# A hybrid mixer and expert-retrieval layer: other groups of token blocks, and finer steps of TensorE and ScalarE

## The chip, the cores and the metric

The kernel runs on one core of a Trainium2 chip. The metric is the device time of one execution in microseconds (us), from the first to the last instruction and what little lies around them. Engines of the core: TensorE (PE; its weight loads are PEld), VectorE (DVE), ScalarE (ACT), GpSimd (POOL), SyncE (SP, which here only issues transfers), and 16 DMA engines that all queues share.

## The reference, cut

One layer over 1024 prompt tokens and 32 sample tokens (8 sequences of 4), width 1024, all float32. First a token mixer, then an expert retrieval with 8 heads.

```python
h = rmsnorm(x, g1) * (1 + sc1) + sh1
proj = h @ w_in + b_in                       # 1024 -> 3 x 512: hp, cv, cg
pool_out = (wsum(hp, windows 2,4,8,16) / cnt - hp) @ w_pool * pool_scale
glu = cv * sigmoid(cg)
conv_out = silu(layernorm(causal depthwise conv(glu, width 31) + conv_b))
x = x + gt1 * (concat(pool_out, conv_out) @ w_out + b_out)
h = rmsnorm(x, g2) * (1 + sc2) + sh2
q = (h @ w_query).reshape(n, 8, 2, 128)
s = einsum('nhpk,hpmk->nhpm', q, sub_keys)   # 128 scores for each half key
sv, si = top_k(s, 16)                        # then top 16 of the 16 x 16 sums
eid, gate = ids of the 16 experts, softmax of their sums
a = einsum('phkd,pd->phk', u_table[eid], h)
out = einsum('phk,phkd->pd', gelu(a) * gate, v_table[eid])
y = rmsnorm(x + gt2 * out, g_final)
```

Each token needs 8 x 16 = 128 rows of `u_table` and 128 rows of `v_table`, 4 KB each.

## The kernel before

**Blocks and slots.** The prompt is cut into 8 blocks of 128 tokens (0 to 7); the samples are block 8 (`SB`). After a start-up that runs block 0 through mixer and queries, a main loop has 9 rounds of `NCH` = 32 slots. In a slot of round p, POOL issues 4 gathers of 128 u rows for block p (L647) and 4 gathers of 128 v rows for block p-1 (L659, none in round 0), DVE forms 4 dot products of gathered u rows with h2 (`chunk`, L1128), and PE adds 4 gathered v tiles, weighted, into two PSUM banks (`tokens`, L1450). Both kinds of gather land in rings of 6 buffers: POOL issues u and v gathers in one fixed order, and a gather waits until DVE (or PE) has used the buffer six gathers back. So either engine can hold up both streams. Round 8 has 8 slots of u for the samples; then only v gathers are left. Below, a place in the loop is written round.slot, as 1.22.

**The other work** is that of the blocks that come next: mixer (norm, projection, convolution, pooling, layernorm, output projection), second norm, queries, scores, and the choice of experts. It is done group by group (`GROUPS`), so that a group shares one load of the nine weight tiles of 2 MB (`w_in` x3, `w_out` x2, `w_query` x4; two places, tile i+2 is loaded when tile i has been used). `lay_out` spreads a list of steps for each group over the slots from `SPAN[g]`, in proportion to costs in `COST` and `COST_BLOCK`, with least distances (`gap`). Every engine walks the same table; within a slot it does its part of the main loop first, then that slot's steps in order. DVE does the steps of a slot one slot later (`DVE_LAG`).

**The steps that matter here.** `in` is the projection of one of 12 column blocks (L1288). `conv` is half of a channel group: 31 products with diagonal matrices (L1304, for the samples another 31 in L1306) that ACT makes just ahead, 8 buffers (`dring`, L689). `pool` is L1321. `out` is the whole output projection of one block (18 matmuls of 512 columns, L1360, L1362), `norm` the second norm on DVE, `turn2` its transposition on PE. `q` is one part of four of a block's queries (L1379, 32 matmuls), `s` its scores (L1389). Then DVE takes the top 16 in six pieces (`top`): piece 0 first copies the scores out of PSUM (L1070), piece 5 finds the expert numbers and then normalises the softmax (L1101), for which it waits for ACT's exponential (L781), which stands in ACT's queue at the slot of piece 5. One part of one block, six pieces, is called a top below; there are four for each block.

**Slots of the groups before:** groups {1,2}: mixer 0.0 to 0.18, queries and tops 0.19 to 0.30, and three tops of block 0 in 0.0 to 0.14; {3,4}: mixer 0.31 to 2.5, tops 2.6 to 2.29; {5,6}: mixer 2.31 to 4.5, tops 4.6 to 4.29; {7,8}: mixer 4.31 to 6.2, tops 6.3 to 6.26. In rounds 1, 3 and 5 the mixer's `in`, `conv` and `pool` lie in slots 3 to 20 (6 to 16 in round 5).

**The samples' modulation.** When block 7 has been normed, SP issues 64 small loads (`sample_mod2`, L433), for which the norm of the samples (`norm` of block 8) waits. In SP's queue they stand before the load of the next round's h2 (`h2_load`, L488), which DVE needs for its first dot product of a round.

## Time and profile before

| | us |
|---|---|
| median of 3 runs | 3988.16 |
| lowest, highest | 3987.86, 4014.05 |
| the profiled execution: its time | 3998.91 |
| the profiled execution: its span | 3996.9 |

The span is 3996.9 us, TensorE's mean granted clock 0.771 of 2.4 GHz. The DMA engines moved 1267.9 MB, a mean of 317 GB/s. A windows view gives, for a stretch of time, the busy time of each engine and the number of its instructions in it, the granted clock (1.0 is 2.4 GHz, 0.5 is 1.2 GHz), the share of time in which the 16 DMA engines were busy, and GB/s. A matmul in float32 leaves two records, so that `x32` in such a view are 16 matmuls of the program. A waits view tells how long an engine sat idle before an instruction, and what ended it.

### The profile page before, as it was taken

The numbers are of one execution on the slowest core, as the hardware profiler recorded it, in microseconds if no ns is written. First come the engines' busy times: TensorE is split into PE (matmuls) and PEld (weight loads), VectorE is DVE, ScalarE is ACT, GpSimd is POOL, SyncE is SP. The second block draws the span as 40 slices with busy tenths as digits, with TensorE's granted clock in tenths as the row PEclk, the third lists the DMA queues.
The fourth block names the chain that finished last, engine by engine and source line by source line (L and its number), as shares of the span: only waits on it lengthen the run. The fifth ranks groups of instructions, "written<-read, shape, count | busy, mean of one in ns | idle before, by whom it ended". The sixth has DMA issues, their size and how long they took to land.

```text
span 3996.9 us, 33455 instructions
## 1 busy us (share of the span) xinstructions
PE 2387.9 (60%) x11133; PEld 1230.3 (31%) x11133; DVE 2094.4 (52%) x4808; ACT 432.3 (11%) x1090; POOL 2310.9 (58%) x2213
## 2 busy tenths in 40 slices
PE   6848442387656664686556555876366644554565
PEld 6637242154212331353123212661023311111111
DVE  0254788633445787344548885324368764444301
ACT  5114100112000000031000001220000000000000
POOL 0032432565675577666756776446566677767654
PEclk8869676698877776898777877877678766666798
DMA  9674744798999899999999999859899889999998
GB/s 307 203 256 148 244 168 151 263 391 304 340 372 374 327 351 356 350 388 344 346 363 349 362 362 361 309 190 345 320 341 348 308 315 388 364 376 365 351 323 268
DMA packets 383071, 1267.90 MB, mean 317 GB/s; under 512 B 36618, under 2 KB 45474, under 8 KB 382885
## 3 DMA queue, kind: packets, MB, share of 16 engines
q0 software_dynamic: 304128, 1107.43, 74.2%
q1 hardware_dynamic: 78773, 158.34, 11.3%
q8 instruction: 89, 1.46, 0.1%
q14 instruction: 81, 0.66, 0.0%
HBM read 1251.51 MB, written 14.72 MB: 317 GB/s over the span
## 4 chain that ended last, share of the span: by engine, by line
PE 27%; POOL 23%; DMA 16%; issue 11%; DVE 11%; another core or an unknown queue 5%; SPq 3%; ACT 2%; DVEq 2%; POOLq 0%; ACTq 0%
DMA v_ring<-in_v_table_dram,eidt 12%; POOL v_ring L659 11%; POOL u_ring L647 11%; PE bank L1450 9%; PE bank L1304 5%; DVE u_ring L1128 4%; PE bank L1362 3%; PE bank L1288 3%; PE bank L1379 3%; DMA u_ring<-in_u_table_dram,eid 3%; SPq L433 2%; PE bank L1321 1%; DVE work L1035 1%; DVEq L1041 1%
## 5 line engine op out<-in xcount | busy, mean ns | idle before, releaser
L1450 PE MATMUL bank<-v_ring,act_x 128*32 128x512 f32 x4224 | 1238.2, 823 | 1045.0 <-DMA v_ring<-in_v_table_dram,eidt 946.6
L1128 DVE CUSTOM_DVE_ANT_0 u_ring<-u_ring,h 128x1024 f32<-128x1024 f32 x1056 | 1272.4, 1225 | 1116.5 <-DMA u_ring<-in_u_table_dram,eid 911.3
L647 POOL DMA_INDIRECT u_ring<-in_u_table_dram,eid x1024 | 1144.6, 1118 | 870.1 <-DVE dot L1128 370.2
L659 POOL DMA_INDIRECT v_ring<-in_v_table_dram,eidt x1056 | 1126.3, 1067 | 788.1 <-PE bank L1450 460.0
L1450 PEld LDWEIGHTS bank<-v_ring,act_x 128*32 128x32 f32 x4224 | 273.6, 136 | 1904.4 <-issue 1877.7
L1379 PE MATMUL bank<-hbuf,wring 128*128 128x128 f32 x2240 | 301.9, 296 | 47.0 <-issue 43.9
L1379 PEld LDWEIGHTS bank<-hbuf,wring 128*128 128x128 f32 x2240 | 287.7, 209 | 82.4 <-issue 81.9
L1304 PE MATMUL bank<-zc,dring 128*128 128x256 f32 (+1 forms) x1024 | 257.7, 395 | 45.4 <-ACT dring L689 30.6
L1304 PEld LDWEIGHTS bank<-zc,dring 128*128 128x128 f32 x1024 | 200.8, 213 | 93.1 <-issue 53.1
L1288 PE MATMUL bank<-hbuf,wring 128*128 128x256 f32 (+2 forms) x896 | 183.5, 366 | 42.2 <-ACT hbuf L702 31.5
L1288 PEld LDWEIGHTS bank<-hbuf,wring 128*128 128x128 f32 x896 | 159.1, 203 | 73.4 <-issue 51.6
L689 ACT ACTIVATE dring<-ident,cw 128x128 f32<-128x128 f32 x512 | 161.3, 390 | 167.7 <-PE bank L1304 73.0
L1151 DVE TENSOR_TENSOR scratch<-bank,mod 128x512 f32<-128x512 f32 x18 | 11.6, 686 | 216.4 <-PE bank L1450 215.1
L1362 PE MATMUL bank<-wring,mixt 128*128 128x512 f32 (+1 forms) x272 | 124.7, 612 | 0.0
L1389 PE MATMUL bank<-keyt,qt 128*128 128x128 f32 x288 | 52.0, 336 | 120.0 <-DVE s_sb L1070 104.1
L791 ACT ACTIVATE dot<-dot 128x32 f32<-128x32 f32 x33 | 7.5, 229 | 816.1 <-DVE dot L1128 634.5
L1389 PEld LDWEIGHTS bank<-keyt,qt 128*128 128x128 f32 x288 | 44.4, 236 | 145.7 <-issue 132.6
L1128 DVE DVE_READ_ACCUMULATOR2_ANT dot<- 128x1 f32 x1056 | 86.4, 82 | 0.0
L781 ACT ACTIVATE gate<-gate 128x32 f32<-128x32 f32 x36 | 8.3, 229 | 648.9 <-DVEq L1090 522.1
L772 ACT ACTIVATE qt<-bank 128x512 f32<-128x512 f32 x36 | 21.4, 594 | 472.9 <-PE bank L1379 319.5
L1362 PEld LDWEIGHTS bank<-wring,mixt 128*128 128x128 f32 (+1 forms) x272 | 49.1, 186 | 75.9 <-issue 75.9
L1321 PE MATMUL bank<-zp,wpw 128*128 128x256 f32 (+1 forms) x300 | 62.5, 355 | 6.2 <-issue 6.1
(198 smaller groups left out, 1611.4 us busy)
## 6 DMA issues: line engine op xcount, KB each, us to landing
wring<-in_w_query_dram SPq DMA_DIRECT2D x19, 2048.0 KB
wring<-in_w_in_dram SPq DMA_DIRECT2D x14, 2048.0 KB
wring<-in_w_out_dram SPq DMA_DIRECT2D x9, 2048.0 KB
v_ring<-in_v_table_dram,eidt POOLq DMA_INDIRECT x1056
wring<-in_w_ada_dram SPq DMA_DIRECT2D x8, 2048.0 KB
u_ring<-in_u_table_dram,eid POOLq DMA_INDIRECT x1024
xr<-in_x_prompt_dram SPq DMA_DIRECT2D x16, 512.0 KB
v_ring<-in_w_ada_dram SPq DMA_DIRECT2D x4, 2048.0 KB
```

The source lines that it names most:

```text
L433: sp.dma_start(out.rearrange("p (n j c) -> p n j c", n=2, j=4), src.unsqueeze(0).broadcast_to([count, 2, 4, P])).then_inc(ready, 16)
L647: pool.indirect_dma_start(u_ring[:, n % NU], None, u_table[0], bass.IndirectOffsetOnAxis(ap=col, axis=0)).then_inc(u_in[n % NU], 16)
L659: pool.indirect_dma_start(v_ring[:, n % NV], None, v_table[0], bass.IndirectOffsetOnAxis(ap=eidt[:, b % RING, t:t + 1], axis=0)).then_inc( ...
L689: last = act.activation(diag_at(g, c, j), ident[:, :], ACT.Copy, scale=cw[:, j, c:c + 1])
L1128: dve.tensor_tensor_reduce(u_ring[:, n % NU], u_ring[:, n % NU], h2[:, b % 2], 1.0, 0.0, ALU.mult, ALU.add, dot[:, b % 2, k:k + 1]).then_i ...
L1288: last = pe.matmul(ps[PROJ[c]][:, 0:n], w[:, k, c * P:(c + 1) * P], h1t[:, k, 0:n], start=(k == 0), stop=(k == KC - 1))
L1304: last = pe.matmul(ps[2 + c % 2][:, 0:np], diag_at(g, c, j), zc[:, c, j:j + np], start=(j == 0), stop=(j == CK - 1))
L1321: last = pe.matmul(ps[4 + c % 2][:, 0:np], m, zp[:, c, PS - i:PS - i + np], start=(n == 0), stop=(n == w))
L1362: last = pe.matmul(bank, mixt[:, k, t0:t0 + n], w[h][:, k, :], start=False, stop=(k == KC - 1))
L1379: last = pe.matmul(ps[4 + i % 2][:, a * P:(a + 1) * P], w[:, k, a * P:(a + 1) * P], h[:, k, :], start=(k == 0), stop=(k == KC - 1))
L1389: last = pe.matmul(ps[7][:, a * P:(a + 1) * P], qt[:, a, :], keyt[:, part * 4 + a, :], start=True, stop=True)
L1450: last = pe.matmul(acc[h][j * S:(j + 1) * S, :], act_x[:, i % 2, j, a:a + S], v_ring[:, n % NV, h * HALF:(h + 1) * HALF], start=(c == 0), ...
```

## The change

Groups become {0}, {1}, {2,3}, {4,5}, {6,7,8}. The slots follow from `SPAN` and from new costs: {1}: mixer 0.0 to 0.18, tops 0.19 to 0.30 (and three tops of block 0 in 0.0 to 0.14); {2,3}: mixer 0.31 to 1.20, all of it in one round, with `in`, `conv` and `pool` in 1.3 to 1.7 and the eight tops in 1.22 to 1.28; {4,5}: mixer 1.31 to 3.7 (`in` to `pool` in 2.3 to 2.19), eight tops in 3.9 to 3.27; {6,7,8}: mixer 3.31 to 5.13 (`in` to `pool` in 4.8 to 4.20), eight tops of blocks 6 and 7 in 5.15 to 5.27; the four tops of the samples alone in 5.31 to 7.10.

- `conv` steps are quarters instead of halves of a channel group, `out` steps quarters of a block's output projection, `q` steps halves of a part; the largest `pool` is split in two.
- Scores go to `s_sb` with two buffers, copied by ACT (`take_scores`) at the step `s`; DVE no longer copies them.
- The exponential (`exp`) and the normalisation (`nrm`) are steps of their own behind the top they belong to.
- The samples' queries are computed with 32 columns instead of 128 (`qs`), one for each part next to block 7's, and kept in `qts`; only the score matmuls are made in four copies.
- `act_x` is filled at slots 0, 1, 10, 18 instead of 0, 8, 16, 24.
- The samples' norm stands in 5.10, that of block 7 in 5.4 (before 6.0 and 5.22). The mixer's working buffers overlap in another way, so that their size falls.

```diff
-GROUPS = [[0], [1, 2], [3, 4], [5, 6], [7, SB]]
+GROUPS = [[0], [1], [2, 3], [4, 5], [6, 7, SB]]
-SPAN = [(0, NCH - 1), (0, NCH - 1), (NCH - 1, 3 * NCH - 2), (3 * NCH - 1, 5 * NCH - 2), (5 * NCH - 1, 7 * NCH - 2)]
+SPAN = [None, (0, NCH - 1), (NCH - 1, 2 * NCH - 1), (2 * NCH - 1, 4 * NCH - 2), (4 * NCH - 1, 6 * NCH - 2)]
...
+    for i, x in enumerate(todo):
+        more, was = todo[i + 1:i + 2], todo[i - 1:i]
+        out += [st for m in more for st in query(*m)] + [("top", *x, 0)] + [("s", *m) for m in more]
+        out += [("exp", *w) for w in was] + [("top", *x, 1), ("top", *x, 2)] + [("nrm", *w) for w in was]
+        out += [("turn", w[1]) for w in was if w[0] == PARTS - 1] + [("top", *x, 3), ("top", *x, 4), ("top", *x, 5)]
...
-    out += [("conv", g, c, h) for c in range(G) for h in range(2)]
-    out += [("pool", g, c) for c in range(G)]
+    out += [("conv", g, c, i) for c in range(G) for i in range(4)]
+    out += [("pool", g, c, 0) for c in range(G)] + [("pool", g, G - 1, 1)]
...
-COST_BLOCK = {"in": 1.9, "conv": 3.6, "pool": 1.9}
+COST_BLOCK = {"in": 1.7, "conv": 1.9, "pool": 1.4}
...
-        s_sb = sb("s_sb", [P, 4, NKEY])
+        s_sb = sb("s_sb", [P, 2, 4, NKEY])
...
+        SPREAD_AT = (0, 1, 10, 18)
...
+            def take_scores(part, b):
+                i = query_no(part, b)
+                act.wait_ge(s_ps, i + 1)
+                if i >= PARTS + 2:
+                    act.wait_ge(s_used, i - 1)
+                act.activation(s_at(part, b), ps[7][:, :].rearrange("p (a m) -> p a m", a=4), ACT.Copy).then_inc(s_taken, 1)
...
                 if i == 0:
-                    if b:
-                        dve.wait_ge(s_ps, n + 1)
-                        dve.tensor_copy(s_sb[:, :, :], ps[7][:, :].rearrange("p (a m) -> p a m", a=4)).then_inc(s_taken, 1)
-                        dve.drain()
-                    else:
-                        dve.wait_ge(s_taken, n + 1)
+                    dve.wait_ge(s_taken, n + 1)
                     key_top(part, b, 0)
...
                     dve.drain().then_inc(found, 1)
-                    dve.wait_ge(exp_ready, n + 1)
-                    dve.tensor_reduce(fsum[:, 0:2], g, AX, ALU.add)
...
+            def normalise(part, b):
+                g = gate[:, b % RING, 2 * part:2 * part + 2, :]
+                dve.wait_ge(exp_ready, query_no(part, b) + 1)
+                dve.tensor_reduce(fsum[:, 0:2], g, AX, ALU.add)
...
-                        elif kind == "top" and step[3] == PIECES - 1:
-                            softmax(*step[1:3])
+                        elif kind == "s":
+                            take_scores(*step[1:])
+                        elif kind == "exp":
+                            softmax(*step[1:])
...
-                            convolve(step[1], step[2], NQ // 2 * step[3], NQ // 2 * (step[3] + 1))
+                            convolve(step[1], step[2], 2 * step[3], 2 * step[3] + 2)
...
-                            mix(step[1])
+                            mix(step[1], step[2] // 2, step[2] % 2 * 4)
```

**What moves on PE in round 1.** Before, the projection of blocks 3 and 4 stood there, a slot's token products (L1450) between every one or two of its column blocks:

```order
L1288 MATMUL bank<-hbuf,wring 128x256 x16
L1450 MATMUL bank<-v_ring,act_x 32x512 x8
L1288 MATMUL bank<-hbuf,wring 128x256 x8
L1450 MATMUL bank<-v_ring,act_x 32x512 x8
L1288 MATMUL bank<-hbuf,wring 128x256 x16
L1450 MATMUL bank<-v_ring,act_x 32x512 x8
L1288 MATMUL bank<-hbuf,wring 128x256 x16
L1450 MATMUL bank<-v_ring,act_x 32x512 x8
```

With the change the same stretch of round 1 (line numbers of the changed kernel: tokens L1522, projection L1333, convolution L1349) holds the projection and the convolution of blocks 2 and 3:

```order
L1333 MATMUL bank<-hbuf,wring 128x256 x56
L1522 MATMUL bank<-v_ring,act_x 32x512 x8
L1333 MATMUL bank<-hbuf,wring 128x256 x40
L1349 MATMUL bank<-zc,dring 128x256 x8
L1522 MATMUL bank<-v_ring,act_x 32x512 x8
L1349 MATMUL bank<-zc,dring 128x256 x54
L1522 MATMUL bank<-v_ring,act_x 32x512 x8
L1349 MATMUL bank<-zc,dring 128x256 x47
L1522 MATMUL bank<-v_ring,act_x 32x512 x8
```

Between two slots' token products there stood 8 or 16 matmuls before, and there stand 47 to 56 now.

**Queries on PE.** Before, those of a full group (q L1379, s L1389), here in round 2 for blocks 3 and 4:

```order
L1379 MATMUL bank<-hbuf,wring 128x128 x32
L1450 MATMUL bank<-v_ring,act_x 32x512 x8
L1389 MATMUL bank<-keyt,qt 128x128 x4
L1450 MATMUL bank<-v_ring,act_x 32x512 x8
L1379 MATMUL bank<-hbuf,wring 128x128 x32
L1450 MATMUL bank<-v_ring,act_x 32x512 x16
```

And those of blocks 2 and 3 in round 1 of the changed kernel (q L1432, s L1457):

```order
L1432 MATMUL bank<-hbuf,wring 128x128 x32
L1457 MATMUL bank<-keyt,qt 128x128 x4
L1432 MATMUL bank<-hbuf,wring 128x128 x32
L1522 MATMUL bank<-v_ring,act_x 32x512 x8
L1457 MATMUL bank<-keyt,qt 128x128 x4
L1432 MATMUL bank<-hbuf,wring 128x128 x32
L1457 MATMUL bank<-keyt,qt 128x128 x4
L1522 MATMUL bank<-v_ring,act_x 32x512 x8
```

Four to eight token products (one or two slots) went with one query part before; now one slot goes with more than one part.

**Exponentials on ACT in round 0.** Before, the one of block 0's part 2 (L781) stood behind every diagonal matrix (L689) and all four convolution results (L727) of the group:

```order
L689 ACTIVATE dring<-ident,cw 128x128 x31
L727 ACTIVATE mixt<-bank,par 128x256
L689 ACTIVATE dring<-ident,cw 128x128 x31
L727 ACTIVATE mixt<-bank,par 128x256
L736 ACTIVATE mixt<-bank,par 128x256
L781 ACT_TABLE_LOAD
L781 ACTIVATE gate<-gate 128x32
```

Now (exponential L824, diagonal matrices L724, square root of the layernorm L782, silu L788) it stands between two steps of the layernorm, and DVE asks for it two slots later:

```order
L782 ACTIVATE hbuf<-bank,eps_c 128x128
L824 ACT_TABLE_LOAD
L824 ACTIVATE gate<-gate 128x32
L788 ACT_TABLE_LOAD
L788 ACTIVATE mixt<-mixt,par 128x128 x4
```

## Rows read from the trace of the kernel before

**Rows 1.** Windows, one stretch for each round: length, PE, PEld, DVE, ACT, POOL, clock, DMA, GB/s

```profile
210.90:732.30 521.40, 244.31 (x1207) 202.08 (x1207) 371.18 (x1027) 84.33 (x208) 173.30 (x127) 0.73 0.53 182
732.30:1140.80 408.50, 280.23 (x1089) 140.96 (x1089) 171.69 (x280) 65.73 (x179) 273.50 (x259) 0.83 0.92 349
1140.80:1567.00 426.20, 253.36 (x1145) 115.67 (x1143) 313.33 (x813) 23.00 (x41) 285.88 (x256) 0.74 0.94 355
1567.00:1969.60 402.60, 275.52 (x1089) 139.10 (x1087) 177.32 (x287) 64.74 (x179) 273.75 (x256) 0.85 0.94 357
1969.60:2391.60 422.00, 246.50 (x1147) 113.26 (x1145) 313.50 (x814) 21.72 (x40) 283.75 (x256) 0.78 0.95 358
2391.60:2893.50 501.90, 317.89 (x1467) 178.56 (x1463) 183.34 (x310) 68.47 (x191) 283.71 (x261) 0.73 0.83 308
2893.50:3311.60 418.10, 243.44 (x1113) 116.62 (x1115) 309.30 (x816) 24.08 (x42) 277.80 (x252) 0.74 0.88 328
3311.60:3678.70 367.10, 186.24 (x515) 40.01 (x512) 163.88 (x268) 4.76 (x12) 263.16 (x257) 0.67 0.97 370
3678.70:3996.90 318.20, 179.65 (x649) 41.62 (x645) 55.90 (x91) 6.70 (x14) 183.44 (x187) 0.84 0.89 319
```

**Rows 2.** Windows of seven stretches inside rounds, same columns

```profile
210.90:330.90 120.00, 60.52 (x268) 52.30 (x269) 84.99 (x219) 22.58 (x60) 52.34 (x40) 0.74 0.78 273
330.90:397.30 66.40, 58.50 (x266) 49.35 (x264) 10.41 (x25) 35.70 (x105) 5.86 (x4) 1.00 0.16 54
506.20:727.40 221.20, 67.84 (x462) 66.12 (x461) 191.78 (x618) 10.70 (x20) 57.02 (x43) 0.65 0.42 146
769.90:1015.70 245.80, 188.94 (x796) 114.02 (x793) 95.13 (x156) 51.43 (x152) 159.15 (x151) 0.88 0.92 352
2486.50:2686.20 199.70, 161.93 (x952) 132.90 (x955) 51.78 (x89) 51.20 (x159) 85.69 (x81) 0.75 0.67 251
1065.20:1086.70 21.50, 20.92 (x66) 7.56 (x62) 8.70 (x14) 0.00 (x0) 11.58 (x12) 1.00 0.82 312
3348.00:3378.00 30.00, 15.48 (x48) 3.64 (x46) 14.66 (x24) 0.00 (x0) 23.11 (x23) 0.67 1.02 407
```

**Rows 3.** Waits between 330 and 400 us, and over the whole span (last row)

```profile
DVE fsum L1101 <- ACT gate L781: 43.7, 1, 43.7
DVE mixt L990 <- PE bank L1336: 11.4, 1, 11.4
...
DVE u_ring L1128 <- DMA h<-h_scratch: 28.7, 1, 28.7
```

**Rows 4.** The chain that ended last, pieces of it: start us, us, what

```profile
49.01 24.36 PE bank L1288 x192
77.00 7.12 PE bank L1304 x62
...
272.49 43.68 PE bank L1288 x192
317.98 13.64 PE bank L1304 x62
...
378.83 14.70 PE bank L1321 x68
...
1067.38 7.06 PE bank L1362 x16
```

**Rows 5.** Groups by line: busy us, mean ns, idle before

```profile
L1450 PE MATMUL bank<-v_ring,act_x 128*32 128x512 f32 x4224 | 1238.2, 823 | 1045.0 <-DMA v_ring<-in_v_table_dram,eidt 946.6 <-issue 77.6 <-ACT act_x L812 16.0
...
L1070 DVE COPY s_sb<-bank 128x512 f32<-128x512 f32 x32 | 22.1, 692 | 5.2 <-PE bank L1389 2.5 <-issue 0.4
```

**Rows 6.** SP's 64 loads of the samples' modulation (2700 to 2900 us): ns min/median/max

```profile
L433 SPq DMA_DIRECT2D mod<-mod_scratch x64: 305/1314/3375, 2785.7 to 2882.0; - x64
```

**Rows 7.** PE's timeline in round 2: start us, us, instruction

```profile
1157.50 5.40 PE L1450 MATMUL bank<-v_ring,act_x 128*32 128x512 f32 x16 [4.10 <-DMA v_ring<-in_v_table_dram,eidt]
...
1179.06 1.94 PE L1450 MATMUL bank<-v_ring,act_x 128*32 128x512 f32 x16
```

230 lines of the change are left out of this document (142 added, 88 removed).

## Prediction

> **What bounds the kernel now.** I read the windows round by round first [rows 1]. The reader should see that no engine is busy throughout, and that the rounds differ. Round 7 (3311.6 to 3678.7 us) has only gathers and no group's work: 367.1 us with the DMA engines busy 0.97 of it. Three of its slots in a row take 30.0 us at 407 GB/s, DMA share 1.02 [rows 2]. So a slot costs 10 us when only gathers count and 11.5 us (367.1 / 32) on the mean of a round. Rounds 1 to 4 lie at 402 to 426 us with shares of 0.92 to 0.95: that is nearly the same floor plus the weight tiles (9 x 2.1 MB / 407 GB/s, 46 us for a group, spread over two rounds). Two rounds are far off. Round 0 takes 521.4 us at a share of 0.53 and DVE busy 371 us. Round 5 takes 501.9 us at 0.83. A round's transfers can only be hidden if the slots stay near 11 us; so the question for each group is how much DVE or PE time stands in one slot beyond that.
>
> Inside round 0 there are two kinds of loss [rows 2]. From 506.2 to 727.4 us DVE is busy 191.8 of 221.2: it works through 48 pieces, eight tops, and ten slots' dot products. And between 330.9 and 397.3 us DVE is busy 10.4 us of 66.4 while PE at full clock (1.00) works off the mixer of two blocks. The waits view says what DVE stands in front of: 43.7 us for an exponential that sits behind ACT's diagonal matrices, then 11.4 us for the mean on PE [rows 3].
>
> **Unit prices.** A slot's four dot products cost DVE 14.66 / 3 = 4.9 us busy [rows 2], 5.1 with gaps. A top then is (221.2 - 10 x 5.1) / 8 = 21.3 us. The change takes the copy out of PSUM from it, 0.69 us and its drain [rows 5], and DVE no longer has it: 20.4 us. PE's mixer of two blocks is 43.7 us (in) + 4 x 13.64 and some waiting (conv), 58, + 14.7 (pool) = 119 us with small rests at full clock; of one block 24.4 + 4 x 7.1 + 8 = 61 us [rows 4], but ACT's diagonals hold the convolution, so I take 80. An output projection is two times 7.06 and their bias matmuls, 16 us; in one slot it makes that slot 21.5 us long instead of 11.5 [rows 2, 4].
>
> **Round 0, group {1} instead of {1,2}.** DVE: 32 x 5.1 = 163, seven tops (three of block 0, four of block 1) 7 x 20.4 = 143, one block's norms, GLU, layernorm and residual 18: 324 us. Above that, the slow beginning stays: its ten slots took 120.0 us at DVE 85.0 busy [rows 2], some 24 us of standing after gaps, with the weight tiles in the DMA. The wait for the mean shrinks, because PE's mixer is 40 us shorter and DVE's seven slots before it are not much shorter: 12 us. The wait for the exponential goes, since it has a step of its own. For two smaller ones (output projection, last scores) 19 us. Sum 379 us, against 521.4: **-142 us**.
>
> **Round 1, group {2,3} in one round.** Five slots (1.3 to 1.7) hold the 119 us of PE's mixer, plus five slots' token products at 1.94 us at full clock [rows 7]: 129 us, where five slots of gathers would be 57. Slots 1.22 to 1.28 hold eight tops: 8 x 20.4 + 7 x 5.1 = 199 us, where seven slots would be 80. The other 20 slots: 20 x 11.5 = 230, two output projections in whole slots 2 x 10 = 20, less 18 because after each crowded stretch the two rings of six are full (12 gathers are 15 us, twice, of which I count a part). Sum 560 us against 408.5: **+151 us**. The weight tiles of the group are hidden in the crowded slots, where the DMA engines are free. This is the price of the change: eight tops that lay over 22 slots of round 2, hidden, now stand in seven.
>
> **Rounds 2 and 3, group {4,5}**, are what {3,4} and {5,6} were in rounds 1 to 4. Round 2 like round 3 before (402.6), with the output projection in quarters over three slots: with tokens and quarters a slot needs 10 to 14 us of PE, so I count 6 us saved, 397. Round 3 like round 4 before (422.0), but the tops in 19 slots instead of 22: DVE 19 x 5.1 + 163 = 260, a few us over DMA in the same slots; the other output projection -6: 424. Together 821, against 426.2 + 402.6 = 829 for rounds 2 and 3 before: **-8 us**.
>
> **Rounds 4 and 5, group {6,7,8}.** The samples share the work of two blocks instead of one. In 2486.5 to 2686.2 us the old group {7,8} needed 161.9 us of PE in 199.7 at clock 0.75 [rows 2], for products of 128 and 32 columns with a weight load each. With 256 and 32 columns they need about 100 us at full clock, the projection 48, tokens 13 x 2 to 5: I take 220 us for slots 4.8 to 4.20 (DMA alone: 150), and 19 x 11.5 + 5 for the others: 445. Round 5: 18 slots at 11.5 = 207, three slots with two output projections +12, DVE in the 14 slots of tops 14 x 5.1 + 163 = 234, with PE's samples' queries about 240. One wait is moved: the 64 loads take 2882.0 - 2785.7 + 1 = 97 us of SP's queue [rows 6], and DVE's first dot of round 6 stood 28.7 us for an h2 load queued behind them [rows 3]. They now start after norm of block 7 (5.4), and the samples' norm (5.10) asks for them six slots, 68 us, later: DVE stands about 31 us in front of it, less what the rings hold. I take 20. Sum 479. Together 924, against 502 + 422 = 924 for rounds 4 and 5: nothing.
>
> **Rounds 6 and 7.** Only the samples' four tops are left, one piece in every other slot, 4.9 + 3.4 us of DVE in an 11.5 us slot: hidden. Both rounds are like round 7 before, 371 each = 742, against 418.1 + 367.1 = 785: **-43 us**.
>
> **Sum.** Rounds 0 to 7 before: 3467.8 [rows 1]. After: 379 + 560 + 821 + 924 + 742 = 3426. That is -42; PE stood 16.0 us in all in front of a filling of `act_x` [rows 5], which is now ordered six or more slots early, and of which I count 10: -52. The tail of 318 us and the start-up are as before. Against the profiled execution's own 3998.9 us that is 3947. Its time lies 10.7 us above the median of the three runs, so the median comes to 3988 - 52 = **3936 us**. The unknowns: round 0 +-20, round 1 +-40 (PE's and DVE's stretches could overlap the gathers more, or wait for each other), {6,7,8} +-30.
>
> **A clock that falls between short pieces.** In round 7, where PE does eight token products and waits, the granted clock is 0.67, and such a set takes 5.40 us; directly behind an output projection it takes 1.94 [rows 1, 7]: engine busy before, 2.4 GHz; idle before, 1.2 GHz. Cutting the output projections into 20 quarters for blocks 4 to 8 puts them between such waits. If they ran at the lower level, each would take 8 instead of 4 us beside 5.4 us of tokens, 13.5 us for a slot with one quarter, and 20 for two; then the quarters save nothing (24 us back) and fine convolution steps in rounds 2 and 4 lose about 1 us in each of 30 slots: 3936 + 55 = 3990. The Trainium skill, "TensorE: Matmul & The Clock Gate", section "HAM oscillation — how this bites in real kernels", has this mechanism: work shorter than the wait for its data starts cold every time. By that rule the time would be 3990 us; this trace agrees where PE has tokens alone, but shows 0.88 from 769.9 to 1015.7 us, where half steps of the convolution lie between tokens [rows 2].
>
> **The rivals.**
> - *Crowding waits for itself* (about 3985): in 1.22 to 1.28 each query part must pass PE (32 matmuls of 128 columns, which is the 7.12 us of 31 such [rows 4], or 14 us at half clock, with 5 us of tokens), ACT, PE, ACT before DVE's 20.4 + 5 us for a top are over. If PE stays at 0.65, as from 506 to 727 us [rows 2], the chain is about as long as DVE's work, and a wait of 5 us a top and some in round 3 and 5 makes +50. Against it: two score buffers.
> - *Slower* (about 4040): the mixer in 1.3 to 1.7 runs at the lower clock because each product waits for a diagonal matrix and each slot for v rows. 119 us then become up to 238. Above +100 us in round 1 the change loses more than round 0 gives. Against it: the same work in round 0 ran at 1.00 [rows 2].
> - *The samples' group is nearly hidden* (about 3875): if 288 columns bring the clock to 1.0 and the gathers run beside it, 4.8 to 4.20 take 160 us instead of 220.
>
> **How the numbers follow.** Forecast 0.52 (3895 to 3975), crowding 0.15, cold quarters 0.10, slower 0.10, samples hidden 0.13. 3936 is that of the first. The range 3865 to 4010 leaves out half of the slower case, part of the last, and little else. A measurement of this kernel tells some 1% (40 us) from no change. Faster by more than that: 0.13 and 0.7 of the first, 0.50. Slower by more: 0.09. Within: 0.41.
>
> **What would show it.** Round 0 ends near 590 us instead of 732, without DVE's wait for L824's exponential; round 1 lasts about 560 us, with DVE over 90% busy for some 200 us at its end and PE for 130 us near its start; rounds 6 and 7 are at 370. The forecast is wrong if round 1 lasts over 600 us, if DVE stands over 40 us in front of the samples' norm, or if rounds 2 to 5 move by more than 30 us.

## The result, and the profile after it

In twenty runs of each kernel on one chip the changed kernel has a median of 4021.6 us (4001.5 to 4044.8) and the kernel before 3992.2 us (3954.8 to 4033.5). The ratio is 1.0093, with a 95% interval of 1.0072 to 1.0114: the change makes the kernel 0.9% slower. The forecast was 3936 us, 1.3% faster, with a range of 3865 to 4010, so it was wrong in direction and in size. The profiled execution of the changed kernel has a span of 4018.5 us, that of before 3996.9.

Windows of the changed kernel, one row for each round (the columns are those of [rows 1]):

```profile
211.00:579.50 368.50, 136.92 (x866) 115.96 (x866) 286.28 (x746) 75.11 (x191) 169.40 (x127) 0.70 0.71 250
579.50:1169.70 590.20, 364.10 (x1719) 221.10 (x1719) 318.39 (x821) 86.21 (x215) 282.57 (x259) 0.80 0.73 268
1169.70:1568.90 399.20, 277.83 (x1087) 139.90 (x1087) 177.23 (x287) 65.96 (x180) 271.92 (x257) 0.84 0.95 361
1568.90:2013.60 444.70, 261.49 (x1145) 123.59 (x1143) 309.24 (x806) 26.18 (x48) 283.84 (x257) 0.76 0.91 339
2013.60:2456.40 442.80, 313.87 (x1431) 178.73 (x1427) 183.39 (x309) 71.72 (x196) 268.86 (x257) 0.84 0.88 327
2456.40:2962.70 506.30, 307.19 (x1475) 167.73 (x1473) 315.79 (x814) 26.34 (x52) 283.64 (x257) 0.74 0.81 293
2962.70:3333.80 371.10, 182.84 (x611) 43.14 (x609) 212.79 (x454) 14.47 (x24) 265.96 (x256) 0.70 0.97 366
3333.80:3704.20 370.40, 180.85 (x532) 40.39 (x530) 185.48 (x352) 11.53 (x21) 272.35 (x257) 0.70 0.98 367
```

Against [rows 1], rounds 0, 2 and 6 are shorter by 153, 27 and 47 us; rounds 1, 3 and 4 are longer by 182, 42 and 21; rounds 5 and 7 are longer by less than 5. That sums to +25 us, and the tail is 4 us shorter, so the span is 21.6 us longer. The price and the gain are both where the prediction put them. What it had wrong is the balance between them.

| round | 0 | 1 | 2 | 3 | 4 | 5 | 6 | 7 | sum |
|---|---|---|---|---|---|---|---|---|---|
| before | 521.4 | 408.5 | 426.2 | 402.6 | 422.0 | 501.9 | 418.1 | 367.1 | 3467.8 |
| forecast | 379 | 560 | 397 | 424 | 445 | 479 | 371 | 371 | 3426 |
| after | 368.5 | 590.2 | 399.2 | 444.7 | 442.8 | 506.3 | 371.1 | 370.4 | 3493.2 |

Three rounds make the miss: round 1 by 30 us, round 3 by 21, round 5 by 27. Five stretches of the changed kernel show them, same columns: PE's mixer of {2,3} (slots 1.3 to 1.9), the eight crowded tops (1.23 to 1.29), the query stretch of {4,5} (3.10 to 3.28), PE's mixer of {6,7,samples} and the query stretch of {6,7} (5.16 to 5.28):

```profile
619.80:778.30 158.50, 137.59 (x634) 105.12 (x636) 37.07 (x62) 54.26 (x154) 55.81 (x55) 0.95 0.61 221
946.40:1150.60 204.20, 107.77 (x691) 77.86 (x691) 172.06 (x582) 15.14 (x28) 68.46 (x61) 0.74 0.60 207
1701.00:1982.30 281.30, 171.42 (x852) 95.74 (x851) 230.02 (x678) 19.52 (x34) 166.30 (x155) 0.77 0.86 321
2115.50:2316.00 200.50, 175.69 (x936) 130.84 (x933) 66.61 (x114) 50.81 (x155) 105.22 (x104) 0.95 0.83 304
2678.90:2933.30 254.40, 178.66 (x1026) 130.09 (x1027) 201.51 (x630) 17.81 (x35) 117.94 (x108) 0.74 0.69 245
```

In the first, PE is busy 137.6 of 158.5 us at clock 0.95. In the second DVE is busy 172.1 of 204.2 and stands only 5.2 us for u rows; the gaps behind its drains belong to its work, so it is the bound. The third and the fifth are less clear: DVE is busy 230.0 of 281.3 and 201.5 of 254.4 us, PE 171.4 and 178.7, and the DMA share is 0.86 and 0.69. By its waits in the third stretch (us in total, times, longest), DVE is near to being full there too:

```profile
DVE u_ring L1171 <- DMA u_ring<-in_u_table_dram,eid: 14.0, 9, 5.7
...
DVE u_ring L1171 <- issue: 3.4, 5, 2.2
```

It stands at most 17.4 of 281.3 us for u rows, so its own work with its gaps takes 264 us or a little more. Whether the stretch would get shorter with less work on DVE is the question of the experiments.

### The profile page after: what moved, and what is told of

It reads as the page before. It is cut to its first block, busy times and chain, and to the rows that moved or that the text cites. A ratio compares the mean times of both kernels' runs of the same rounds, so it can differ in the third digit from the quotient of the medians.

```text
span 4018.5 us, 33641 instructions
## 1 busy us (share of the span) xinstructions
PE 2368.2 (59%) x11229; PEld 1215.0 (30%) x11229; DVE 2079.1 (52%) x4776; ACT 453.0 (11%) x1125; POOL 2296.6 (57%) x2213
## 4 chain that ended last, share of the span: by engine, by line
PE 24%; POOL 23%; DVE 15%; DMA 15%; issue 12%; another core or an unknown queue 4%; ACT 2%; SPq 2%; DVEq 2%; POOLq 0%; ACTq 0%
POOL v_ring L694 12%; POOL u_ring L682 11%; DMA v_ring<-in_v_table_dram,eidt 10%; PE bank L1522 8%; DVE u_ring L1171 5%; PE bank L1349 5%; PE bank L1333 4%; PE bank L1432 3%; DMA u_ring<-in_u_table_dram,eid 2%; SPq L468 2%; DVE work L1081 1%; PE bank L1411 1%; PE bank L1368 1%; DVEq L1087 1%
## 5 line engine op out<-in xcount | busy, mean ns | idle before, releaser
L1522 PE MATMUL bank<-v_ring,act_x 128*32 128x512 f32 x4224 | 1226.1, 811 | 1064.4 <-DMA v_ring<-in_v_table_dram,eidt 950.9
L694 POOL DMA_INDIRECT v_ring<-in_v_table_dram,eidt x1056 | 1138.1, 1078 | 870.3 <-PE bank L1522 536.6
L682 POOL DMA_INDIRECT u_ring<-in_u_table_dram,eid x1024 | 1118.7, 1092 | 824.1 <-DVE dot L1171 337.9
L1522 PEld LDWEIGHTS bank<-v_ring,act_x 128*32 128x32 f32 x4224 | 268.8, 135 | 1931.4 <-issue 1919.2
L1432 PE MATMUL bank<-hbuf,wring 128*128 128x128 f32 x1984 | 279.6, 301 | 73.7 <-issue 60.8
L1432 PEld LDWEIGHTS bank<-hbuf,wring 128*128 128x128 f32 x1984 | 262.8, 213 | 109.3 <-issue 98.8
L1349 PE MATMUL bank<-zc,dring 128*128 128x256 f32 (+1 forms) x1024 | 241.1, 374 | 52.8 <-ACT dring L724 43.1
L1333 PE MATMUL bank<-hbuf,wring 128*128 128x256 f32 (+2 forms) x896 | 179.2, 364 | 43.5 <-ACT hbuf L737 28.0
L1349 PEld LDWEIGHTS bank<-zc,dring 128*128 128x128 f32 x1024 | 168.2, 195 | 90.5 <-issue 42.4
L1333 PEld LDWEIGHTS bank<-hbuf,wring 128*128 128x128 f32 x896 | 152.7, 203 | 75.2 <-issue 39.1
L724 ACT ACTIVATE dring<-ident,cw 128x128 f32<-128x128 f32 x512 | 159.9, 390 | 135.1 <-PE bank L1349 51.3
L1194 DVE TENSOR_TENSOR scratch<-bank,mod 128x512 f32<-128x512 f32 x18 | 11.6, 686 | 211.8 <-PE bank L1522 210.5
L1457 PE MATMUL bank<-keyt,qt 128*128 128x128 f32 x256 | 48.2, 346 | 66.9 <-ACT qt L808 64.2
L808 ACT ACTIVATE qt<-bank 128x512 f32<-128x512 f32 x32 | 19.1, 595 | 467.8 <-PE bank L1432 395.4
L1457 PEld LDWEIGHTS bank<-keyt,qt 128*128 128x128 f32 x256 | 41.1, 244 | 78.3 <-ACT qt L808 69.9
```

The lines of the kernel that those rows point to most:

```text
L682: pool.indirect_dma_start(u_ring[:, n % NU], None, u_table[0], bass.IndirectOffsetOnAxis(ap=col, axis=0)).then_inc(u_in[n % NU], 16)
L694: pool.indirect_dma_start(v_ring[:, n % NV], None, v_table[0], bass.IndirectOffsetOnAxis(ap=eidt[:, b % RING, t:t + 1], axis=0)).then_inc( ...
L724: last = act.activation(diag_at(g, c, j), ident[:, :], ACT.Copy, scale=cw[:, j, c:c + 1])
L1333: last = pe.matmul(ps[PROJ[c]][:, 0:n], w[:, k, c * P:(c + 1) * P], h1t[:, k, 0:n], start=(k == 0), stop=(k == KC - 1))
L1349: last = pe.matmul(ps[2 + c % 2][:, 0:np], diag_at(g, c, j), zc[:, c, j:j + np], start=(j == 0), stop=(j == CK - 1))
L1432: last = pe.matmul(ps[4 + i % 2][:, a * P:(a + 1) * P], w[:, k, a * P:(a + 1) * P], h[:, k, :], start=(k == 0), stop=(k == KC - 1))
```

## The experiments

Each kernel is the changed one with the edit shown. The round lengths of all of them, from each one's profiled execution, and the ratio to the kernel before of the same chip:

| kernel | 0 | 1 | 2 | 3 | 4 | 5 | 6 | 7 | ratio, 95% interval |
|---|---|---|---|---|---|---|---|---|---|
| changed | 368.5 | 590.2 | 399.2 | 444.7 | 442.8 | 506.3 | 371.1 | 370.4 | 1.009 (1.007 to 1.011) |
| old_groups | 513.8 | 377.4 | 440.4 | 390.4 | 429.0 | 425.1 | 466.8 | 377.4 | 1.004 (1.000 to 1.007) |
| half_tops | 325.7 | 534.4 | 398.9 | 434.4 | 458.5 | 489.0 | 368.6 | 363.1 | 0.984 (0.978 to 0.991) |
| exp_at_once | 371.7 | 596.0 | 399.9 | 435.1 | 447.2 | 497.0 | 365.6 | 367.8 | 1.011 (1.007 to 1.014) |
| coarse | 364.2 | 586.7 | 410.5 | 437.0 | 432.4 | 515.9 | 367.2 | 366.4 | 1.015 (1.007 to 1.024) |
| few_loads | 369.1 | 589.3 | 408.7 | 443.7 | 443.8 | 481.1 | 370.7 | 370.4 | 1.008 (1.005 to 1.012) |
| split_query | 366.4 | 588.3 | 394.7 | 429.2 | 454.1 | 502.1 | 372.2 | 368.8 | 1.010 (1.005 to 1.016) |
| half_query | 368.3 | 597.7 | 403.4 | 429.7 | 448.7 | 489.5 | 371.0 | 371.3 | 1.006 (1.003 to 1.010) |
| old_mean_late | 483.6 | 395.4 | 431.8 | 388.4 | 441.8 | 439.4 | 471.9 | 372.8 | 1.000 (0.996 to 1.004) |
| both_half | 322.1 | 531.7 | 394.2 | 403.5 | 447.2 | 452.3 | 367.4 | 366.3 | 0.963 (0.957 to 0.969) |
| warm | 370.1 | 610.0 | 396.2 | 460.3 | 480.1 | 506.1 | 389.5 | 375.6 | 1.038 (1.031 to 1.045) |
| best1 | 488.5 | 406.3 | 425.3 | 389.4 | 428.1 | 423.9 | 416.6 | 371.4 | 0.979 (0.973 to 0.985) |
| six_groups | 367.6 | 512.2 | 490.1 | 389.9 | 438.4 | 429.4 | 460.2 | 375.6 | 1.012 (1.004 to 1.019) |
| new_plus | 366.6 | 597.6 | 407.1 | 424.6 | 452.8 | 474.2 | 373.2 | 368.5 | 1.004 (1.000 to 1.008) |

A round that an edit doesn't touch scatters between these executions: with the new groups round 2 takes 394 to 409 us and round 4 takes 443 to 459 (without coarse and warm, which change them). Rounds 4 to 7 read differently where the groups differ. So a difference of 10 to 15 us in a single round of one trace is a hint and no more.

**The groups alone.**

```
-GROUPS = [[0], [1], [2, 3], [4, 5], [6, 7, SB]]
+GROUPS = [[0], [1, 2], [3, 4], [5, 6], [7, SB]]
-SPAN = [None, (0, NCH - 1), (NCH - 1, 2 * NCH - 1), (2 * NCH - 1, 4 * NCH - 2), (4 * NCH - 1, 6 * NCH - 2)]
+SPAN = [None, (0, NCH - 1), (NCH - 1, 3 * NCH - 2), (3 * NCH - 1, 5 * NCH - 2), (5 * NCH - 1, 7 * NCH - 2)]
```

> The changed kernel with only its groups and their spans put back to {0}, {1,2}, {3,4}, {5,6}, {7,samples}; finer steps, scores in two buffers and everything else stay as changed. Theory: the time was lost by the regrouping, since round 1 (590 us in the changed kernel) has to hold the whole group {2,3}, and the tops of rounds 3 and 5 lie in 19 and 13 slots. Then round 0 comes back up to 480 to 500 us (368 changed, 521 before: a wait for the exponential is gone), round 1 falls to about 400, round 3 to 397 to 405, round 5 to 475, round 6 goes back up to 385; rounds 0 to 7 sum to about 3370 and the whole is 3890 to 3930 us, 2 to 2.5% below the kernel before. Rival: the finer steps and ACT's copy of the scores cost the time, so rounds 3 and 5 stay about 20 us above the kernel before each, and the whole is 3960 us or more.

The rounds moved to and from the places expected (round 0 +145, round 1 -213, round 3 -54, round 5 -81 against the changed kernel), but round 0 came to 513.8 instead of 480 to 500, round 6 to 466.8 instead of 385, and the whole to 1.004 instead of 0.975 to 0.98: a miss of 2 to 3%.

This run also divides the loss. With all else as changed, the new groups take the ratio from 1.004 (1.000 to 1.007) to 1.009 (1.007 to 1.011): the regrouping costs some 0.6%. What is left of the change with the old groups, the finer steps among it, gains nothing: 1.004. The rounds of this kernel flatter it, since its profiled execution, 3943.1 us, is the fastest of ten, 30 us below their median.

DVE's waits of this kernel (us in total, times, longest), first in round 0, then in round 6, say where it went:

```profile
DVE mixt L1036 <- PE bank L1384: 56.6, 1, 56.6
...
DVE scratch L1065 <- DMA xr<-x_scratch: 38.4, 1, 38.4
```

In round 0 the wait for the exponential, 43.7 us in [rows 3], is 1.9 us, and in its place the wait for the mean has grown from 11.4 us to 56.6. DVE stands for PE's mixer of two blocks, and a step of its own for the exponential only moves the place where it stands. In round 6 DVE stands for the samples' folded rows, which stand in SP's queue behind the 64 loads.

**The exponential directly behind its top.**

```
-        out += [("exp", *w) for w in was] + [("top", *x, 1), ("top", *x, 2)] + [("nrm", *w) for w in was]
-        out += [("turn", w[1]) for w in was if w[0] == PARTS - 1] + [("top", *x, 3), ("top", *x, 4), ("top", *x, 5)]
+        out += [("top", *x, 1), ("top", *x, 2)]
+        out += [("turn", w[1]) for w in was if w[0] == PARTS - 1] + [("top", *x, 3), ("top", *x, 4), ("top", *x, 5), ("exp", *x), ("nrm", *x)]
```

and the same for block 0's tops.

> The changed kernel with the exponential and the normalisation of a top put back directly behind its last piece, as before the change; the two score buffers, ACT's copy, the fine steps and the new groups stay. My step says that the separation is worth about 43 us in round 0 (DVE's wait behind ACT's diagonal matrices) and 1 to 2 us for each crowded top elsewhere: round 0 goes from 368 to about 405, round 1 +10, the whole +40 to +60 us against the changed kernel. Rival: the wait was bound to the mixer of two blocks and is gone with the group {1} anyway: the whole moves by less than 15 us.

The whole moved as the rival had it. Its reason holds only in part, since in round 0 a wait is back,

```profile
DVE mixt L1036 <- PE bank L1384: 14.7, 1, 14.7
DVE fsum L1144 <- ACT gate L824: 13.8, 1, 13.8
```

yet the round is 3 us longer, not 37, because the waits for the mean (17.4 us in the changed kernel) and for u rows (28.2 instead of 36.4) are shorter by about as much. The ratios are 1.011 and 1.009.

**The mean of two blocks late in round 0** (old groups).

```
+        if g == 1:
+            cut = steps.index(("mean", g))
+            spread(steps[:cut], 0, 14)
+            spread(steps[cut:], 14, NCH - 1)
+        else:
+            spread(steps, *SPAN[g])
```

and block 0's tops in slots 0 to 14 instead of 0 to 17.

> Old groups with the changed steps, as in the run old_groups, and the mixer of {1,2} in round 0 spread so that the mean comes in slot 0.14 instead of 0.8 and all tops of block 0 stand ahead of it. In the run old_groups round 0 took 513.7 us: the exponential's wait (43.7 us before) was gone and DVE stood 56.6 us for the mean instead, in slot 0.9 (65.1 us). Theory: a queue that runs in order stands for PE's mixer wherever its first dependent step is, unless enough other work is ahead of it; 6 more slots of 5.1 us ahead of the mean take 25 to 35 us off the wait, and round 0 goes to 475 to 490. Rival: DVE's whole load or PE's start sets round 0, and the wait shows up at a third place: 505 us or more. Rounds 1 to 7 as in old_groups.

Round 0 fell from 513.8 to 483.6, as expected. The larger waits of DVE for other things than u rows, in place of the one of 56.6 us, and what is left of that one:

```profile
DVE st L1076 <- DMA h_scratch<-h: 13.6, 1, 13.6
DVE eidt L1159 <- PE bank L1476: 12.2, 1, 12.2
DVE scratch L1058 <- PE bank L1416: 9.3, 1, 9.3
DVE fsum L1149 <- ACT gate L829: 6.5, 1, 6.5
...
DVE mixt L1041 <- PE bank L1389: 2.2, 1, 2.2
```

But the edit also pushes the eight tops of {1,2} from 0.22 to 0.28 into the two slots 0.27 and 0.28, and round 1, where no change was expected, rose from 377.4 to 395.4. Rounds 0 to 7 sum to 3425.1 us, and to 3420.3 in old_groups; the ratios are 1.000 (0.996 to 1.004) and 1.004 (1.000 to 1.007). A gain for the whole is not shown.

**Half of each top's search.** The kernel leaves out the second half of each search, so it computes something else.

```
-                dve.match_replace(rep, vals[:, 0:8], src, -3.0e38)
                 dve.max_index(idx[:, 0:8], vals[:, 0:8], src)
                 dve.drain()
-                dve.max(vals[:, 8:16], rep)
-                dve.drain()
-                dve.max_index(idx[:, 8:16], vals[:, 8:16], rep)
-                dve.drain()
```

> The changed kernel with part of the computation left out: every search for the 16 largest finds only the first 8; the replacement, the second maximum and the second index are not computed, and the places of the other 8 hold constants (their gates come out as zero, and their gathers fetch a row that is fetched already; the number of gathers is the same). That takes 4 x 1.2 + 2 x 1.6, about 8 us, off each top of 20.4 us on DVE and nothing off PE, ACT, the queues or the gathers. Theory that DVE's tops bound rounds 0, 1, 3 and 5: round 0 about -55, round 1 -45 to -65 (eight tops), round 3 -45 (down to its floor of gathers, 400), round 5 -40 to -50, rounds 2, 4, 6, 7 unchanged; the whole about 3820 us (-4% against the kernel before). Rival that in the crowded slots DVE stands in front of the chain query, copy, scores, copy on PE and ACT at the lower clock: round 0 still -55, but rounds 1, 3 and 5 each move by less than 20 us; the whole is above 3910 us.

Round 0 fell by 43 us and round 1 by 56, seven and eight tops at 6 to 7 us each: there DVE's tops are the bound. Round 3 fell by 10 instead of 45, round 5 by 17 instead of 40 to 50, and both are hardly more than the scatter (round 4, which has no tops, reads 16 us longer). So in the query stretches of rounds 3 and 5 DVE alone is not the bound, and my theory for them was wrong. In 3.10 to 3.28 the time that DVE gave back became a wait for u rows, 55 us instead of 17:

```profile
DVE u_ring L1166 <- DMA u_ring<-in_u_table_dram,eid: 49.7, 17, 7.9
...
DVE u_ring L1166 <- issue: 5.4, 6, 3.5
```

**Half of each query.** `for k in range(KC // 2)` in place of `range(KC)` in `query` on PE, which leaves out half of each sum.

> The changed kernel with part of the computation left out: the queries of the prompt blocks sum over 4 of 8 parts of the width, 16 matmuls instead of 32 for each half of four heads. That takes 3.6 us (at 2.4 GHz) to 7 us (at 1.2 GHz) of PE off each of the eight queries of a group and nothing off DVE or the gathers. If PE's query slots pace rounds 3 and 5, round 3 falls by 25 to 40 us and round 5 by 20 to 40; if DVE does, both stay within 8 us. Round 1 falls by less than 15 us in either case, since halving the tops took 56 us from it (DVE bounds it).

Round 3 fell by 15, round 5 by 17: below the 20 to 40 of "PE sets the pace", above the 8 of "DVE does". Neither was right; the whole moved from 1.009 to 1.006.

**Both cuts at once.**

> The changed kernel with both cuts at once, so part of the computation is left out: each search finds 8 instead of 16 (about 8 us off each top on DVE), and each query of a prompt block takes 16 instead of 32 matmuls for half of four heads. Alone they took 10 and 15 us off round 3 (445 to 434 and 430), and 17 and 17 off round 5 (506 to 489 and 490). Theory of two queues that hold each other up in turn: either is late in other slots, rings of six rows (1.5 slots) pass that on, and only with both lighter does the stretch run at the gathers' pace: round 3 at 400 to 410, which is more than the two single gains together. Rival, two separate shares: the gains add, round 3 at 418 to 422 and round 5 at 470 to 475. Second rival, neither engine is the cause: round 3 stays at 430. Round 1 falls by 56 as with the tops alone, or a little more.

Round 3 fell by 41 us to 403.5 and round 5 by 54 to 452.3, while the single cuts gave 10 and 15, and 17 and 17: that is well beyond the scatter. The medians agree, where a round's scatter plays no part: against the changed kernel's 1.009 the ratio is lower by 0.025 with half the tops, by 0.003 with half the queries, and by 0.047 with both, where the two together give 0.028. The same stretch 3.10 to 3.28 (19 slots) in the four kernels, in the order half_tops, half_query, both_half (the changed one stands above, with 281.30):

```profile
1601.10:1873.40 272.30, 168.45 (x863) 95.11 (x863) 181.46 (x438) 19.51 (x34) 158.17 (x153) 0.78 0.87 328
```

```profile
1705.20:1973.10 267.90, 135.43 (x609) 59.36 (x609) 229.85 (x678) 19.62 (x34) 174.57 (x155) 0.73 0.91 337
```

```profile
1590.90:1834.20 243.30, 134.49 (x610) 56.88 (x609) 180.92 (x438) 19.52 (x34) 167.97 (x153) 0.76 0.96 365
```

The reader should see the DMA share: 0.86 in the changed kernel, 0.87, 0.91, and 0.96 with both. The gains are -9, -13 and -38 us: more than they add up to. How one engine's lateness reaches the other is in POOL's waits of the same stretch, first the changed kernel,

```profile
POOL v_ring L694 <- PE bank L1522: 53.4, 11, 10.0
...
POOL u_ring L682 <- DVE dot L1171: 17.4, 3, 8.5
```

then half_tops,

```profile
POOL v_ring L694 <- PE bank L1524: 67.8, 11, 12.2
```

half_query,

```profile
POOL v_ring L694 <- PE bank L1522: 25.5, 7, 9.2
...
POOL u_ring L682 <- DVE dot L1171: 20.5, 6, 5.2
```

and both_half, where it no longer stands for DVE:

```profile
POOL v_ring L694 <- PE bank L1524: 27.5, 10, 8.4
```

One POOL queue issues the gathers of both rings, in a fixed order. While it stands for a v row that PE has not used, it doesn't fetch the next u row, and while it stands for DVE it doesn't fetch v. With DVE made lighter the queue stood for PE longer (67.8 us instead of 53.4), and most of the gain was gone. With PE lighter it still stood 20.5 us for DVE. The engines are late in different slots, and six rows are only one and a half slots.

The traces allow a test of this, slot by slot. Call an engine's own time in a slot the slot's length less its waits for gathered rows. In the changed kernel, half_tops, half_query and both_half, in this order:

| us | 3.10 to 3.28 | 5.15 to 5.28 |
|---|---|---|
| DVE's own time, summed | 268, 221, 257, 206 | 246, 211, 233, 183 |
| the larger of DVE's own, PE's own and 10.2, summed | 293, 277, 266, 238 | 290, 282, 258, 220 |
| measured | 281, 272, 268, 243 | 265, 252, 249, 209 |

(10.2 us is where the shortest slots of rounds 6 and 7 lie, in which only gathers count. PE's own time sums to 151 to 198 us, always less than DVE's.) The larger of the two engines' sums is 4 to 19% too low; the sum over slots of the larger is within 4% in round 3 and 4 to 12% too high in round 5, where the rings carry a part over.

What makes PE late is in the chain of waits of the changed kernel (start us, us, what; two records are one product):

```profile
1700.83 0.58 PE bank L1432 x2
...
1707.27 0.61 ACT qt L808
...
1707.92 1.16 PE bank L1457 x8
1709.08 1.87 PE bank L1522 x16
1710.94 6.67 PE bank L1432 x58
...
1723.08 0.61 ACT qt L808
...
1723.72 2.09 PE bank L1457 x8
```

The one set of token products at 1709.08 is all that stands between a query with its scores and the next query: with copy and scores one query holds PE for some 15 us between two sets of tokens, where a slot of gathers is 11.5.

**The parts of a query apart.** First half ahead of piece 0, second half ahead of piece 2, scores ahead of piece 4.

```
-        out += [st for m in more for st in query(*m)] + [("top", *x, 0)] + [("s", *m) for m in more]
+        nq = [st for m in more for st in query(*m)]
+        out += nq[:1] + [("top", *x, 0)] + [("exp", *w) for w in was] + [("top", *x, 1)] + nq[1:2] + [("top", *x, 2)]
...
+        out += [("top", *x, 3)] + nq[2:] + [("s", *m) for m in more] + [("top", *x, 4), ("top", *x, 5)]
```

> The changed kernel with the query steps of the next top placed apart: first half ahead of piece 0, second half ahead of piece 2, scores ahead of piece 4 (before: both halves and the scores ahead of piece 1, in one slot). The same work. Theory formed from the first four runs (halving the tops left round 3 at 434 us, so DVE alone does not bound it): in rounds 3 and 5 each slot with a whole query holds up PE (tokens 2.6 to 5.4, query 7 to 14, the wait for ACT's copy, scores 2 us: 16 to 22 us), PE is late with its v rows, POOL's one queue stands for them and brings the u rows late too. Then round 3 falls from 437-445 to 415-425 and round 5 by 10 to 20 us; round 1, which DVE bounds, stays within 10 us; the whole -30 to -40 us. Rival: the gathers of v and u lose the time by themselves, and nothing moves by more than 10 us.

Round 3 fell by 15.5 us to 429.2, close to the expected 415 to 425; its query stretch took 269.5 us, and POOL stood 18.8 us for PE in it instead of 53.4. Round 5 moved by 4, and the median not at all (1.010). Round 4, which has no queries, read 11 us longer, and 15 us is about the scatter of a round. So POOL's shorter wait for PE is there in the one stretch; a gain in time is not shown by this run.

**Fewer loads for the samples.** 16 loads for the first group of 32 partitions, then three copies of it, instead of 64 loads.

```
-                for q in range(4):
-                    for r in range(NS):
-                        p0 = q * S + r * TS
-                        for a, n in ((S2, 3), (A2, 4)):
-                            mod_row(mod2[p0:p0 + TS, a], n, 1 + r, TS, mod2_in)
+                for r in range(NS):
+                    for a, n in ((S2, 3), (A2, 4)):
+                        mod_row(mod2[r * TS:(r + 1) * TS, a], n, 1 + r, TS, mod2_in)
+                sp.wait_ge(mod2_in, 16 * (2 + NS * 2))
+                for q in range(1, 4):
+                    sp.dma_start(mod2[q * S:(q + 1) * S, S2:A2 + 1], mod2[0:S, S2:A2 + 1]).then_inc(mod2_in, 16)
```

> The changed kernel with the modulation rows of the samples brought in 16 loads and 3 copies from partition group to partition group, instead of 64 loads; all else the same. My step says that the samples' norm in round 5 waits 20 us for the 64 loads (measured in the changed kernel: slot 5.11 lasts 32.8 us, DVE stands 23.0 us). Then slot 5.11 falls to about 12 us, round 5 from 506 to 483 to 488, everything else stays, the whole -20 us. Rival: what DVE gives back there is taken again by the crowded queries of 5.16 to 5.28, and round 5 moves by less than 8 us.

Round 5 fell by 25 us to 481.1. Slot 5.11 took 32.7 us in the changed kernel, with this wait of DVE, and 10.1 here:

```profile
DVE st L1071 <- DMA mod<-mod_scratch: 23.0, 1, 23.0
```

```profile
2614.60:2624.70 10.10, 5.29 (x18) 1.29 (x16) 8.84 (x13) 0.29 (x1) 8.13 (x7) 0.67 0.94 330
```

In the medians (1.008 against 1.009) 25 us of 4000 can't be told apart.

**Coarse steps.** All quarters of an output projection, both halves of a query, two quarters of a convolution at a time and the last two parts of `pool` stand in one slot.

```
+        whole = {"out": 4, "conv": 2, "q": 2}.get(i[0], 1)
+        if whole > 1 and i[-1] % whole != whole - 1 or i[0] == "pool" and i[2:] == (G - 1, 0):
+            return 0
```

> The changed kernel with its TensorE steps laid out in the old sizes: all quarters of an output projection in one slot, halves of a convolution, both halves of a query, the pool's last two parts in one slot. Nothing else differs. My step says that the quarters give 24 us in rounds 2 to 5 (6, 6, 0, 12), so the whole is 10 to 25 us above the changed kernel. Rival of the cold quarters: pieces between waits run at half clock and give nothing, the coarse one is as fast or up to 50 us faster, and the granted clock of rounds 2 and 4 is higher than in the changed kernel. Third: ACT's copies and PE's steps are hidden either way, and both are within 10 us.

Rounds 2 and 5 read 11 and 10 us longer, 3 and 4 read 8 and 10 shorter: +3 over the four, where I had 24 for the quarters. The ratio is 0.6% higher, which would be 24 us, but the intervals (1.007 to 1.024, and 1.007 to 1.011) overlap: whether the quarters gain anything stays open. The rival of the cold quarters has nothing for it either: the granted clock of rounds 2 and 4 is 0.83 and 0.86, and 0.84 and 0.84 with fine steps.

**PE kept busy.** 16 products with a zero matrix ahead of each slot's tokens.

```
+                for h in range(2 if c else 0):
+                    for j in range(4):
+                        for _ in range(2):
+                            pe.matmul(acc[h][j * S:(j + 1) * S, :], zero[:, :], gfin[:, 0:HALF], start=False, stop=False)
```

> The changed kernel with 16 matmuls more ahead of every slot's token products (from slot 1 of a block on), which add a product with a zero matrix to the same sums, so the results are the same. They are ready at once and stand ahead of the wait for the v rows, so they cost PE 1.9 us at 2.4 GHz (5.4 at 1.2) and keep it busy in what was idle time. Theory that the lower clock matters in the query slots: the granted clock of rounds 3 and 5 rises from 0.75 to 0.9 or more, queries take 7 instead of up to 14 us, tokens 1.9 instead of 5.4, and round 3 falls by 10 to 25 us. Rival: the products come on top, PE's slots get longer and rounds 2 to 5 rise by 10 to 40 us. Rounds 6 and 7, which the gathers bound, stay at 371 in either case, with the granted clock higher than 0.70 if the added work is what sets it.

The clock rose as intended, from 0.76 to 0.89 in round 3 and from 0.70 to 0.90 in round 7, and the rival came true: round 3 +16, round 4 +37, round 1 +20, the whole 1.038. Round 7, bound by the gathers, took 375.6 us; round 6, which was expected to stay at 371, took 389.5. The expectation priced the 16 products with the 1.9 us of a slot's eight token products; behind an output projection at full clock they took 3.7 us. The query stretch of this kernel:

```profile
1721.20:2016.40 295.20, 219.39 (x1505) 111.63 (x1505) 230.01 (x679) 19.52 (x34) 170.77 (x156) 0.88 0.84 309
```

PE is busy 48 us more at a clock that is higher by 0.11, and the stretch is 14 us longer. A higher clock bought with these products doesn't pay for them; what it would give for nothing, this run can't say.

**One group more.** `[[0], [1], [2], [3, 4], [5, 6], [7, SB]]`, with {2} in the first 22 slots of round 1 and {3,4} in the next 40.

> The changed steps with the groups {0}, {1}, {2}, {3,4}, {5,6}, {7,samples}: one group more, whose weight tiles (9 of 2.1 MB, 46 us at 407 GB/s) are read once more. Round 0 keeps the gain of a group {1} (366 us); block 2's four tops lie in five slots of round 1 (4 x 20.4 + 5 x 5.1 = 107 instead of 57 us), and the eight tops of {3,4} in 12 slots of round 2 (163 + 61 = 224 instead of 138 us). Theory: rounds 1 and 2 at 470 and 500 us, together with round 0 about 1335, as much as old_groups (1331) and 20 less than the changed kernel (1358): the crowding costs what round 0 gives, wherever the cut is put. Rival: the DMA of the added tiles makes it worse, over 1370. Later rounds as in old_groups.

Rounds 1 and 2 took 512 and 490 us; with round 0 that is 1370, where I had 1335 (old_groups: 1332, changed: 1358). So another cut of the groups doesn't avoid the price either. Whether the 35 us over my figure are the added weight tiles or more crowding than I counted, this run doesn't tell.

**The edits together, with old and with new groups.** best1 is old_groups with the late mean, the fewer loads and the query's parts apart; new_plus is the changed kernel with the last two.

> Old groups with the changed steps, and three edits that were looked at alone: the mean of {1,2} late in round 0, 16 loads and 3 copies instead of 64 loads for the samples, and the query's halves and scores placed apart. From old_groups (a ratio of 1.004 to the kernel before): round 0 -30, round 6 -30 (slot 6.9 lasts 49.1 us there, standing for the 64 loads), the queries -15 in round 2 and -15 in rounds 4 to 6: -60 to -90 us, 3890 to 3920 us, a ratio of 0.98 to 0.99. If the waits move on to the next dependent step each time, it stays above 3950 us.

> The changed kernel with its new groups and the two edits of best1 that also fit it: 16 loads and 3 copies for the samples, and the query's halves and scores placed apart. Together with best1 (old groups, the same two edits, and the late mean) it prices the regrouping itself. If the regrouping is what costs the time, this one comes to 4018 - 25 (the loads, measured in round 5) - 13 (the queries) = 3980 us in the profile, a ratio of about 1.00 to the kernel before, and lies 1.5 to 2.5% above best1 (0.979); round 1 is still 585 to 600 us. If the two edits are what made best1 fast and the groups don't matter, it comes within 1% of best1, 0.989 or lower.

best1 is 2.1% faster than the kernel before (3878.7 us against 3958.3 on the same chip) and faster than the changed one. Its windows of rounds 0, 1 and 6:

```profile
210.40:698.90 488.50, 244.52 (x1207) 201.02 (x1207) 367.30 (x1023) 86.25 (x213) 174.66 (x127) 0.75 0.55 194
698.90:1105.20 406.30, 274.67 (x1085) 140.34 (x1087) 172.47 (x280) 66.18 (x180) 272.26 (x259) 0.83 0.92 353
...
2771.90:3188.50 416.60, 266.49 (x1140) 123.58 (x1137) 240.52 (x541) 19.60 (x37) 277.51 (x258) 0.73 0.95 354
```

new_plus came to 1.004, as the first theory of its expectation had it (3980 us forecast, 3999 measured), with round 1 at 597.6. So the regrouping is what keeps the changed kernel above best1. How much it costs depends on what else is in the kernel: 0.6% between old_groups and the changed kernel, 2.5% between best1 and new_plus. best1 also has the late mean, for which old_mean_late shows 0.4%, with intervals that overlap (rounds 0 and 1 together take 894.8 us in best1 and 891.2 in old_groups). A part of the rest is seen: fewer loads and the parts apart find more to gain with the old groups. Round 6 of best1 is 50 us shorter than that of old_groups, the 38.4 us for the folded rows among them, where round 5 of few_loads gained 25.

## Why the prediction was wrong

Point by point, in its own order.

*Round 0, 379 us.* Measured 368.5, and the cause is as stated: old_groups has 513.8, so nearly all of the 153 us come with the group {1}. Two of its reasons were not right. With a step of its own the wait for the exponential does go (43.7 us before, 1.9 in old_groups; 13.8 in exp_at_once, none in the changed kernel), but the time is not saved with it: the wait for the mean takes its place, and round 0 of old_groups is only 8 us shorter than before. And the wait for the mean was 17.4 us, not 12 (the waits of round 0: `DVE mixt L1036 <- PE bank L1384`).

*Round 1, 560 us.* Measured 590.2. The crowded stretch of seven slots took 204.2 us (199 forecast). PE's stretch of seven slots took 158.5 at clock 0.95, where five slots at 129 and two at 11.5 make 152. The other 18 slots took 227.5, which is 18 x 11.5 + 20 as forecast. The term that failed is the credit of 18 us for rings that are full after a crowded stretch: the 18 slots around took their full 11.5 us and the outputs' 20. Behind the tops one slot, 1.30, took 4.8 us, but 1.31 and 2.0 took 14.3 and 14.6. Behind PE's stretch 1.10 to 1.12 took 11.6, 11.0 and 12.2: the ring of u rows was not full there, since POOL had stood for PE and DVE had waited for u rows all along (619 to 779 us):

```profile
POOL v_ring L694 <- PE bank L1522: 87.6, 6, 22.1
DVE u_ring L1171 <- DMA u_ring<-in_u_table_dram,eid: 85.0, 18, 26.1
```

18 + 5 + 6.5 is the 30. (The 119 us of the two blocks' mixer are 43.7 + 58 + 14.7 = 116; that changes little.)

*Rounds 2 and 4, 397 and 445 us.* Measured 399.2 and 442.8. In round 4 two terms were off and cancelled: PE's slots 4.8 to 4.20 took 200.5 us at clock 0.95 instead of 220, and the 19 others 242 instead of 224. The rival that the samples' group is nearly hidden needed 160.

*Round 3, 424 us, and round 5, 479 us.* Measured 444.7 and 506.3. The step that failed is "DVE 19 x 5.1 + 163 = 260, a few us over DMA in the same slots": it takes the larger of two sums over a stretch. But such a sum holds only if the other engine's lateness falls into the same slots or the rings can carry it over. DVE's own work was forecast well, 260 us against 264 or a little more; what came on top is its wait for u rows, in slots where POOL stood for PE. The stretch took 281.3 us, and the 13 slots around it 163.4, the 164 that 424 leaves for them: the whole miss lies in this step. It fell to 243.3 only with both engines made lighter. In round 5 the same step had "about 240" for 14 slots, which took 265.4, and the other 18 took 240.9 where the forecast has 239. The wait for the 64 loads, the other term there, was right: 20 forecast, 23.0 in the waits, 25 by few_loads.

*Rounds 6 and 7, 371 us each.* Measured 371.1 and 370.4.

*`act_x`, -10 us.* PE's wait for it is gone from the group of the token products (16.0 us in [rows 5]), but their idle time is not less: 1064.4 us in all, and 1045.0 before, of which the wait for v rows is 950.9 and was 946.6.

```profile
L1522 PE MATMUL bank<-v_ring,act_x 128*32 128x512 f32 x4224 | 1226.1, 811 | 1064.4 <-DMA v_ring<-in_v_table_dram,eidt 950.9 <-issue 106.7 <-DVEq L1195 5.2
```

That the wait was hidden already, because the v rows come late anyway, fits this; no run has the filling alone changed, so it is not shown.

*The rivals.* "Crowding waits for itself" had the right places and a size of the right order (+50 in all for rounds 1, 3 and 5; measured +30, +21 and +27, 78 in all). Its mechanism was DVE's wait for ACT's copy, and that is small: 6.2 us in round 1, 3.6 in round 3, 10.8 in round 5. It should have been priced through POOL's queue. "Slower" came nearest by its number, 4040 us, but not by its cause: the mixer in 1.3 to 1.7 did not run at the lower clock, it had 0.95. That the result lies near it is chance. For the cold quarters coarse shows nothing: the clock of rounds 2 and 4 is nearly the same. The Trainium skill, "TensorE: Matmul & The Clock Gate", section "HAM oscillation — how this bites in real kernels", has it that work shorter than the wait for its data starts cold every time. This trace agrees where PE has tokens alone (0.70 in rounds 6 and 7), but neither coarser steps nor a busier PE made the kernel faster.

*The sum.* 3947 us were forecast for the profiled execution. 67 us in the rounds and the 10 of `act_x`, less 4 us of a shorter tail, make 4020; its time is 4020.4. Of the prediction's own signs, the first two did not show (round 1 stayed under 600 us, DVE stood 23 us for the samples' norm), the third did: rounds 2 to 5 came 48 us above their forecast and 40 above the kernel before. DVE was busy 84% of round 1's crowded stretch, not over 90%. The gains of round 0 (153) and rounds 6 and 7 (44) were forecast at 185 and came to 197. The losses of round 1 (151 forecast, 182 measured) and of rounds 2 to 5 (8 us of gain forecast, 40 of loss measured) decided the sign. With an error of 70 us on terms of 150 to 200 that nearly cancel, 0.50 for "faster by over 1%" and 0.09 for "slower by over 1%" was too sure; half of the answer hung on a credit and on one floor that no row had shown.

What stays open: why round 3 with the mixer of {5,6} takes 388 to 390 us in four kernels that have the new steps, where the kernel before took 402.6; whether the quarters gain anything; and whether six_groups lost its 35 us to tiles or to crowding.

## What to carry to other kernels

Where two engines feed from rings that one queue fills in a fixed order, a stretch costs more than the larger of the two engines' sums, and up to the sum over its slots of the later engine where the rings are short against the distance between busy slots: price it slot by slot, and expect little from making one engine lighter alone. A wait taken out of an in-order queue comes back at the next step that depends on the same work (43.7 us for the exponential became 56.6 for the mean); other work has to be put ahead of it, and even then the gain can go elsewhere, as with the late mean (30 us less in round 0, 18 more in round 1). And work that is moved from a long stretch, where most of it was hidden, into a short one is paid in full: eight tops in seven slots cost 124 us more than seven slots of gathers, where in the kernel before eight tops in 23 slots (2.7 to 2.29, and 4.7 to 4.29) had taken 305 to 310 us, 41 to 45 more than 23 slots of gathers.

## What the runs showed of the hardware

Executions of one kernel scatter by 1 to 2% on the same chip, and the longer ones tend to have a lower granted clock of TensorE. The kernel before has 24 executions beside few_loads between 3951.8 and 4024.3 us, with mean clocks of 0.772 to 0.786, and a correlation of -0.71 between the two (-0.60 without the three longest, of 4014 us and more); the changed kernel's 20 have 0.773 to 0.784 and -0.46. Which of the two brings the other, no run shows. A difference of 25 us, as that of the loads, is seen in the rounds of two traces but not in such medians.

Taking matmuls away lowered the clock: half_query has 0.73 in round 3 (0.76 with whole queries) and 0.756 to 0.769 over its runs. Adding matmuls raised it to 0.88 over the whole kernel, and cost 3%. Work on PE is not free because PE is half idle; and of PE's work taken away in half_query, 36 us of busy time in 3.10 to 3.28, 13 came back as time.
